# RoPE's rotate-half by a permutation matmul in place of a projection with swapped weights, in a two-layer hybrid backbone

**Profile.** The page is one execution under the profiler, slowest core; times in us unless marked ns, Lnnn a source line. Parts: engine busy times, 40 slices in busy tenths (PEclk is TensorE's granted clock), DMA queues, the critical chain, the costliest instruction groups (busy, mean ns, idle before and its releaser), DMA issues.

```text
span 15017.6 us, 98895 instructions; the slowest of 8 cores (14856.2 to 15017.6 us)
## 1 busy us (share of the span) xinstructions
PE 5669.3 (38%) x19726; PEld 2219.7 (15%) x19726; DVE 6973.8 (46%) x9508; ACT 3613.3 (24%) x7145; POOL 4026.2 (27%) x3071
## 2 busy tenths in 40 slices
PE   5335587775111111114455554346411111111454
PEld 3112232221000000001112131112100000000121
DVE  1332221123688888883111103322278888888211
ACT  2323365465111111111111123224411111111111
POOL 0011200000344444442122200011034444444211
PEclk8667787777555555556777766567755555555676
DMA  3334400000000000003444443342000000000343
GB/s 100 71 72 100 87 11 20 6 11 9 4 0 2 0 2 0 2 0 69 84 93 83 83 104 68 64 96 63 12 4 0 2 0 2 0 2 0 69 79 77
DMA packets 547820, 583.97 MB, mean 39 GB/s; under 512 B 111200, under 2 KB 507936, under 8 KB 541344
## 3 DMA queue, kind: packets, MB, share of 16 engines
q0 software_dynamic: 307056, 285.14, 12.4%
q1 hardware_dynamic: 240176, 292.51, 6.1%
HBM read 714.12 MB, written 135.99 MB: 57 GB/s over the span
## 4 chain that ended last, share of the span: by engine, by line
DVE 31%; PE 29%; DMA 16%; issue 13%; ACT 7%; POOL 2%; DVEq 1%; SPq 0%; ACTq 0%; POOLq 0%
PE ps L154 29%; DVE tmpf L154 16%; DVE arena L154 10%; DMA arena<-w_in 8%; DVE tmpb L154 5%; ACT tmpf L154 5%; DMA arena<-w_in_sw 1%; ACT arena L154 1%; POOL arena L154 1%; POOL tmpf L154 1%; DMA arena<-ssm_b 1%; DVEq L151 1%; DMA arena<-w_mod 1%; DMA arena<-s_qd 1%; ACT tmpb L154 1%
## 5 line engine op out<-in xcount | busy, mean ns | idle before, releaser
L154 PE MATMUL ps<-arena 128*128 128x512 bf16 (+3 forms) x16296 | 4693.0, 440 | 2880.0 <-DMA arena<-w_in 1054.7
L154 PEld LDWEIGHTS ps<-arena 128*128 128x128 bf16 (+1 forms) x16296 | 1728.8, 111 | 5557.2 <-issue 4711.2
L154 ACT ACTIVATE tmpf<-ps 128x512 f32<-128x512 f32 (+3 forms) x1886 | 1040.6, 575 | 5797.7 <-PE ps L154 5661.6
L154 POOL TENSOR_TENSOR tmpf<-tmpf,arena 128x512 f32<-128x512 f32 (+2 forms) x1152 | 1529.8, 1355 | 3077.0 <-ACT tmpf L154 2040.6
L154 PE MATMUL ps<-tmpb,arena 128*128 128x512 bf16 x768 | 449.0, 585 | 4999.2 <-DVE tmpb L154 4999.2
L154 ACT ACTIVATE arena<-ps 128x512 bf16<-128x512 f32 (+3 forms) x3190 | 1558.5, 547 | 1395.1 <-PE ps L154 1303.0
L154 POOL TENSOR_TENSOR tmpf<-arena 128x256 f32<-128x256 f32 (+1 forms) x1024 | 1492.3, 1488 | 1195.4 <-DVE arena L154 1195.4
L154 DVE TENSOR_TENSOR tmpf<-tmpf,arena 128x512 f32<-128x512 f32 (+2 forms) x1152 | 996.5, 896 | 370.0 <-ACT tmpf L154 366.1
L154 ACT ACTIVATE tmpf<-arena,pws 128x512 f32<-128x512 f32 (+4 forms) x896 | 416.4, 525 | 2488.0 <-DVE arena L154 2487.0
L154 DVE TENSOR_TENSOR arena<-tmpf 128x512 f32<-128x512 f32 (+2 forms) x1072 | 916.1, 888 | 146.2 <-ACT tmpf L154 45.8
L154 DVE TENSOR_TENSOR tmpf<-arena 128x1 f32<-128x1 f32 (+2 forms) x1536 | 933.1, 607 | 35.2 <-DVE arena L154 2.3
(11 more groups left out here) (91 smaller groups left out, 3148.0 us busy)
## 6 DMA issues: line engine op xcount, KB each, us to landing
arena<-w_in POOLq DMA_DIRECT2D x162, 1024.0 KB, 9.7
arena<-w_bo POOLq DMA_DIRECT2D x72, 512.0 KB, 5.5
arena<-xres SPq DMA_DIRECT2D x14, 2048.0 KB, 15.1
xres<-arena SPq DMA_DIRECT2D x12, 2048.0 KB, 9.4
s_oT<-stageb SPq DMA_DIRECT2D x39, 512.0 KB, 3.0
arena<-w_in_sw POOLq DMA_DIRECT2D x18, 1024.0 KB, 16.0
arena<-w_out POOLq DMA_DIRECT2D x18, 1024.0 KB, 11.8
arena<-s_oT SPq DMA_DIRECT2D x8, 2048.0 KB, 17.8
```

Of the source, the lines that this page charges most:

```text
L154: ins = getattr(e, nm)(*a, **kw)
```

**Starting point.**

| what | before |
|---|---|
| time, median of 2 runs | 14996.29 us (14996.23 to 14996.35) |
| profiled execution: its time, its span | 15019.14 us, 15017.6 us |
| busy: PE, DVE, ACT, POOL | 38%, 46%, 24%, 27% of the span |
| instructions: PE, DVE, ACT, POOL | 19726, 9508, 7145, 3071 |
| software DMA queue | 285.14 MB |
| chain that ended last: DVE, PE, DMA | 31%, 29%, 16% |
| chain: DMA of w_in, DMA of w_in_sw | 8%, 1% |
| granted TensorE clock, slowest core | 0.626 |

**Computes.**

```python
def _apply_rope(x, cos, sin):
    half = x.shape[-1] // 2
    x1, x2 = xf[..., :half], xf[..., half:]
    return jnp.concatenate([x1 * c - x2 * s, x1 * s + x2 * c], axis=-1)
...
q_pe = _apply_rope(q_pe, *rope['mla'])      # 8 heads x 32, from the second MLA projection
... _apply_rope(k_pe, *rope['mla'])         # 1 x 32
dq, dk = _apply_rope(dq), _apply_rope(dk)   # 8 x 64 each
gq = _rms_norm(gq, p['gqa_q_norm']); gk = _rms_norm(gk, p['gqa_k_norm'])
gq, gk = _apply_rope(gq), _apply_rope(gk)   # 8 x 64 and 2 x 64
```

**Patch.** The swapped projections of the sample unit, and the loads of `w_in_sw`, are gone. A new helper, `perm_apply`, multiplies the float32 tile `a_f` (already evicted to SBUF, and for GQA already normalised and scaled) by a float32 permutation matrix, and evicts the result as `s_f`. The second scaling of GQA's swapped tile is gone too. Two permutation matrices are loaded once at the start, and the host builds them.

```diff
+            def perm_apply(src_f, rows, perm):
+                dst_f = tmpf.next()
+                ps = ring_g.next()
+                mm_group(ps, ps[0:rows, :], [(perm[0:rows, 0:rows], src_f[0:rows, :])], reads=[perm, src_f])
+                acopy(dst_f[0:rows, :], dst_f, ps[0:rows, :], ps)
+                return dst_f
+
             wb = load_w(w_in, D, 0, 416)
-            wsw = load_w(w_sw, D, 0, 32) if u.sample else None
...
                 if u.sample:
-                    kpes_f, cons = evac_f(32)
-                    proj_fm(wsw, 0, hk, [hT], cons, M=32)
+                    kpes_f = perm_apply(kpe_f, 32, perm32)
...
                         a_f, cons_a = evac_f(32)
                         proj_fm(wqb, 512 + 32 * h, qk, [qan], cons_a, M=32)
-                        s_f, cons_s = evac_f(32)
-                        proj_fm(wqb, 768 + 32 * h, qk, [qan], cons_s, M=32)
+                        s_f = perm_apply(a_f, 32, perm32)
...
             def fm_cols(c_lo, c_sw, ntile, dst_scr, dst_key, col0, outrows=None, norm=None):
                 wb = load_w(w_in, D, c_lo, 128 * ntile)
-                wsw = load_w(w_sw, D, c_sw, 128 * ntile) if u.sample else None
...
                     if u.sample:
-                        s_f, cons_s = evac_f(128)
-                        proj_fm(wsw, 128 * j, hk, [hT], cons_s)
-                        if norm is not None:
-                            P.op('dve', lambda e, s_f=s_f, rr=rr: e.scalar_tensor_tensor(
-                                out=s_f[:, :], in0=s_f[:, :], scalar=cv(l, norm + 1), in1=rr[:, :], op0=ALU.mult,
-                                op1=ALU.mult), reads=[s_f, colv, rr], writes=[s_f])
+                        s_f = perm_apply(a_f, 128, perm64)
```

More of the change, by code:

```diff
@@ L263, in build_program @@
     I['mask4'] = din('mask4', [128, 4])
+    I['perm64'] = din('perm64', [128, 128])
+    I['perm32'] = din('perm32', [128, 128])
     I['rope64o'] = din('rope64o', [2, 128, 512])
@@ L324, in build_program @@
     mask4 = sb([128, 4], F32, 'mask4')
+    perm64 = sb([128, 128], F32, 'perm64')
+    perm32 = sb([128, 128], F32, 'perm32')
     tmpf = Ring([sb([128, 512], F32, 'tmpf') for _ in range(20)])
@@ L341, in build_program @@
     P.op('sp', lambda e: e.dma_start(out=mask4[:], in_=I['mask4']), writes=[mask4], dma=True)
+    P.op('sp', lambda e: e.dma_start(out=perm64[:], in_=I['perm64']), writes=[perm64], dma=True)
+    P.op('sp', lambda e: e.dma_start(out=perm32[:], in_=I['perm32']), writes=[perm32], dma=True)
     P.op('act', lambda e: e.activation(out=silc[:], in_=cvec[:], func=AF.Sigmoid), reads=[cvec], writes=[silc])
@@ L1555, in _host_prep @@
         m['mask4'] = mk
+        p64 = np.zeros((128, 128), f)
+        for mm_ in range(128):
+            p64[64 * (mm_ // 64) + ((mm_ % 64) + 32) % 64, mm_] = 1.0
+        p32 = np.zeros((128, 128), f)
+        for mm_ in range(32):
+            p32[(mm_ + 16) % 32, mm_] = 1.0
+        m['perm64'] = p64
+        m['perm32'] = p32
         m['rope64o'] = np.ascontiguousarray(shared['rope64'][:, :, 512 * j:512 * j + 512])
```

**Forecast.** In the sample projections no engine was taken as full; TensorE waits mostly for w_in, whose loads GpSimd issues behind rope multiplies. The terms -66 + 17 + 45 - 32 - 25 = -61 us gave 14,940 us, between 14,850 and 15,020.

**Effect.** The kernel now needs 0.7% more time.

The change made the kernel slower: 15119.23 us (median of 35 runs) against 15035.38 us (median of 34 runs of the kernel before, measured beside it). The ratio is 1.007 with a 95% interval of 1.0047 to 1.0093, so the loss is clear of the noise, though under 2%. This ratio and those of the experiments leave out executions in which part of the chip ran in a slower state that the kernels here show at times, so they differ a little from the ratios of the medians. The prediction was 14,940 us.

What follows compares the result with a forecast made beforehand.

Steps and rivals of the forecast that it cites:

- The place: Sample-unit projections, about 0.9 to 1.7 ms and 9.6 to 10.2 ms of the span: nearly all of the -61 us.
- the plain tiles: 60 dq, dk and MLA key tiles: 7.2 us become 3.6 + 0.85 + 1.7 = 6.1 us, minus 66 us.
- the normalised ones: 28 normalised tiles: permutation waits for scaling, its result comes at 1116.5 instead of 1115.9, plus 17 us.
- the MLA queries: 40 rotary query tiles: 1.7 us become 3.4 us, plus 68 us, 45 counted because GpSimd's multiply paces them anyway.
- the loads: Sample projections: swapped loads' waits vanish, minus 32 us; remaining loads slightly relieved, perhaps minus 25 us; most w_in wait stays.
- one price for all tiles: Sample projections: a projection of eight bf16 matmuls takes 3.62 us.
- the pause only: Before each permutation: 0.60 us eviction and about 0.25 us handover, in which in-order TensorE stands still.
- The float32 matmul as such: Permutation on TensorE: 421 ns on 128 columns, so 512 columns should need 1.7 us.
- The prediction's own way to the slower side: Sample projections: loads' issue closes each group; plain tiles give nothing, MLA queries cost 68 us, normalised 17: about 15,080 us.

**Why the prediction was wrong.**

The prediction was 61 us faster; the kernel became slower by 0.7% (1.0047 to 1.0093). The main cause: the permutation needs its tile evicted, and for GQA normalised, so TensorE, which takes its matmuls in program order, stops before each of 128 permutations (176 us of waits in all, as the mean of the eight cores), and its granted clock falls in those stretches (1.00 is the upper level of 2.4 GHz, 0.50 the lower of 1.2 GHz). The two stages that project the sample unit grew from 1598 to 1758 us: TensorE is idle 92 us longer there, though the waits for loads fell by 69 us, and busy 68 us longer, though it has 528 matmuls fewer. The loss sits in the MLA rotary queries (10.4 to 28.9 us a block of 512 tokens, clock 0.96 to 0.53) and the normalised GQA tiles (the queries 21.6 to 36.7 us, clock 1.00 to 0.71). With the same permutations ordered one or two tiles behind their projections, the stages took 1507 us and the kernel was 0.8% faster than the one before (ratio 0.9921, 0.9864 to 0.9977).

- **The place was right.** The prediction put all effect into the sample projections; the other stages differ by 16 us or less. Its sum was -66 us for the plain tiles (those of differential attention and the MLA key), +17 for the normalised ones, +45 for the MLA queries and -57 for the loads; measured were +86, +92 and, as the rest of the 160 us, -18 for plain tiles and loads together.
- **The step that failed: one price for all tiles, taken from a stretch at half clock.** The prediction priced a swapped projection at 3.6 us from one GQA key tile, where TensorE ran at the lower level. Those of the GQA queries ran at clock 1.00: two projections, 16 matmuls, took 3.62 us there, and a tile 5.4 us (21.6 over four). What was removed was worth half as much as assumed, while the wait for eviction and scaling doesn't shrink with the clock (2.41 us with TensorE at the upper level, 2.48 at the lower). The estimate of plus 17 us for the normalised tiles came out at about plus 86 us (60 in the GQA queries of layer 0, 14 in those of layer 1, 12 in the keys).
- **The granted clock was taken as given.** The prediction mentioned that TensorE stands still, and charged the pause only. With idle time filled by matmuls that nobody reads, the clock of both query groups of layer 0 returned to 1.00, and the stages fell from 1758 to 1643 us. Of the 166 us that the MLA and GQA queries had lost in both layers, half (83 us) came back. With the permutations ordered behind their projections, the same matmuls kept TensorE busy 708 us in place of 826.
- **The MLA queries were undersized.** Plus 45 us was forecast, with the argument that GpSimd's multiply paces them; they grew by 92 us (18.5 on each of four blocks in layer 0, 17.8 on the one in layer 1). GpSimd was busy 9.24 of 10.50 us there before the change, but that didn't hide a chain of 3.68 us a tile. In the kernel before with the wait alone added, the group took 16.8 us at clock 0.89; with the permutation projected ahead, 14.3 us at 0.90; with both the wait and the float32 permutation, 28.9 us at 0.53. So neither part alone brings the clock to 0.53 there, and the two together do.
- **The plain tiles gave almost nothing.** The differential queries and keys, loads included, went only from 63.3 to 60.5 us a block. At the upper level a plain tile takes 3.77 us after the change, 0.95 us of wait in it, while two projections, 16 matmuls, take 3.62 us at that level: nothing to gain where the clock was up. With the permutation left only in these tiles and in the MLA key, the two stages took 1574 us against 1599 on the same four cores.
- **The loads' waits behaved as forecast.** In the two stages TensorE's waits for the swapped weights (33 us) are gone, and those for `w_in` fell from 407 to 371 us; forecast were 32 and 25 us. The 176 us of waits that the permutations brought outweigh both.
- **The float32 matmul as such isn't the cause.** It was estimated at 1.7 us at half clock from transposes and measured as two matmuls of together 1.88 to 2.05 us at that level, 1.0 to 1.1 us at the upper one. The Trainium skill, "FP8 and Floating Point Precision", section "TensorE Precision Notes", counts four passes for true float32. The trace agrees: at the upper level the next matmul starts 0.93 us after a permutation starts (1047.23 to 1048.16), the time of four bf16 matmuls of 226 ns (16 in 3.62 us). The kernel before, with only the wait added and no float32 work, took 1804 us in the two stages, more than the changed one.
- **The prediction's own way to the slower side, 15,080 us, came near the loss by luck.** It put the plain tiles and the loads at nothing, which is near the -18 us measured, but the MLA queries at 68 us (92) and the normalised tiles at 17 us (86), for another reason (the issue of the loads) and without the fall of the clock.

What is not separated: how the 83 us that the two query groups still lose with the idle time filled divide among the wait, the longer float32 matmul and the matmuls added to fill, why the MLA queries kept a clock of 0.89 with the wait alone, and how much of the gain of 0.8% the order alone would have brought without the permutation.

**What to carry to other kernels.**

Replacing an independent matmul by a cheaper one that depends on the eviction just before it takes work from TensorE and puts ScalarE's and VectorE's latency into TensorE's program order; here a gain clear of the noise came only when the dependent matmul was issued a tile or two behind, which turned a loss of 0.7% into a gain of 0.8%. Price removed matmuls by the granted clock of their own stretch, not by one tile from another, and check whether the clock falls where the change leaves pauses. If a change removes matmuls and TensorE's busy time rises, look at the granted clock of that stretch first.

**What was unexpected of the hardware.**

- TensorE idled 0.83 us in each MLA tile of 3.68 us and spent the rest in matmuls, and yet its granted clock there was 0.53, nearly the lower level (1.2 GHz) throughout.
- Adding matmuls made a stage faster: in the GQA queries 98 matmuls took 29.0 us at clock 1.00, where 40 had taken 35.6 us at 0.76.
- A float32 matmul with a 32x32 stationary tile takes nearly as long as one with 128x128: a pair took 1.88 us against 2.05 us at the lower level, 1.01 against 1.10 us at the upper.
